# A hybrid decoder on one core: the second tile by halves ahead of routing, the last two expert pairs by halves into shared banks, and the sums over later keys in two parts ahead of a weight split

**Profile.** How to read it: one execution, slowest core, us unless ns; L and a number is a source line. 1 busy time by engine, 2 the same in 40 slices (tenths; PEclk the granted TensorE clock), 3 DMA queues, 4 the chain that set the end, 5 groups by cost and what they waited for, 6 DMA issues and landing times.

```text
span 746.2 us, 11713 instructions
## 1 busy us (share of the span) xinstructions
PE 721.7 (97%) x4960; PEld 553.9 (74%) x4960; DVE 412.4 (55%) x584; ACT 271.7 (36%) x371; POOL 163.8 (22%) x109
## 2 busy tenths in 40 slices
PE   8999999999999899999999999999999999999994
PEld 6998999999988644444489999999999865343441
DVE  5677456666485723443585745757564764243345
ACT  3565544545342111111257354555453320111122
POOL 2984695000020010000000448900001001010000
PEclk9999999999999999999999999999999999999998
DMA  8836575344489879999426467643437797799941
GB/s 334 301 122 206 191 253 183 115 136 148 137 370 351 321 292 397 421 420 421 166 69 257 147 195 246 201 168 113 170 113 285 310 402 288 313 422 420 421 181 58
DMA packets 30670, 187.78 MB, mean 252 GB/s; under 512 B 4052, under 2 KB 4632, under 8 KB 10008
## 3 DMA queue, kind: packets, MB, share of 16 engines
q1 hardware_dynamic: 24768, 173.03, 60.4%
q10 hardware_dynamic: 4120, 7.68, 3.1%
q0 software_dynamic: 1728, 6.29, 2.3%
HBM read 180.36 MB, written 3.15 MB: 246 GB/s over the span
## 4 chain that ended last, share of the span: by engine, by line
PE 82%; DVE 8%; POOL 5%; ACT 2%; DMA 2%; issue 1%; DVEq 0%; POOLq 0%; SPq 0%; ACTq 0%
PE ps L1768 15%; PE ps L1369 14%; PE ps L1371 13%; PE ps L1370 13%; PE ps L1809 8%; DVE w_lo L868 2%; PE ps L1600 2%; PE ps L1485 2%; PE ps L1824 2%; PE ps L1789 2%; PE ps L1825 2%; PE ps L1609 1%; PE ps L1739 1%; POOL full_turns L785 1%; ACT w_hi L491 1%; DMA pos_i<-positions 1%
## 5 line engine op out<-in xcount | busy, mean ns | idle before, releaser
L868 DVE TENSOR_TENSOR w_lo<-raw,w_hi 128x2048 fp32r<-128x2048 f32 x68 | 154.7, 2280 | 76.3 <-ACT w_hi L491 75.9
L1369 PE MATMUL ps<-hT_hi,w_lo 128*128 128x256 f32 x640 | 184.5, 288 | 0.0
L1370 PE MATMUL ps<-hT_lo,w_hi 128*128 128x256 f32 x640 | 180.9, 283 | 0.0
L1371 PE MATMUL ps<-hT_hi,w_hi 128*128 128x256 f32 x640 | 180.9, 283 | 0.0
L491 ACT ACTIVATE w_hi<-raw 128x2048 fp32r<-128x2048 f32 x68 | 121.0, 1785 | 160.7 <-PE ps L1371 147.5
L1369 PEld LDWEIGHTS ps<-hT_hi,w_lo 128*128 128x128 f32 x640 | 122.0, 191 | 3.1 <-issue 2.4
L1370 PEld LDWEIGHTS ps<-hT_lo,w_hi 128*128 128x128 f32 x640 | 122.1, 191 | 0.2
L1371 PEld LDWEIGHTS ps<-hT_hi,w_hi 128*128 128x128 f32 x640 | 122.1, 191 | 0.0
L1768 PE MATMUL ps<-ring,xg 128*64 128x512 f32 x512 | 112.7, 593 | 0.0
L1768 PEld LDWEIGHTS ps<-ring,xg 128*64 128x64 f32 x512 | 36.4, 137 | 71.1 <-issue 70.8
L1268 DVE TENSOR_TENSOR xt<-xt,ps 128x512 f32<-128x512 f32 x64 | 39.7, 681 | 78.0 <-PE ps L1825 77.4
(11 more groups left out here) (261 smaller groups left out, 1239.0 us busy)
## 6 DMA issues: line engine op xcount, KB each, us to landing
ring<-moe_weights SPq DMA_DIRECT2D x96, 1024.0 KB, 13.0
raw<-mix_weights SPq DMA_DIRECT2D x64, 1024.0 KB, 5.0
x_rows<-xt ACTq DMA_DIRECT2D x4, 512.0 KB
raw<-mix_weights SPq DMA_DIRECT2D x4, 384.0 KB, 4.5
cst<-constants ACTq DMA_DIRECT2D x1, 1083.0 KB, 5.9
xt<-x SPq DMA_DIRECT2D x2, 512.0 KB, 4.6
raw<-mix_weights SPq DMA_DIRECT2D x2, 512.0 KB, 10.8
out<-hn SPq DMA_DIRECT2D x2, 512.0 KB, 2.7
```

Source lines behind the costliest of these rows:

```text
L868: dve.tensor_tensor(lo[:, 0:width], raw[:, u % RAW_SLOTS, 0:width], hi[:, 0:width].bitcast(F32), ALU.subtract).then_inc(split_lo, 1)
L1369: pe.matmul(out_, lhs[1], rhs[0], start=start, stop=False, **kw)
L1370: pe.matmul(out_, lhs[0], rhs[1], start=False, stop=False, **kw)
L1371: return pe.matmul(out_, lhs[0], rhs[0], start=False, stop=stop, **kw)
```

**Starting point.**

| what | value |
|---|---|
| median of 3 runs | 747.76 us (747.35 to 748.85) |
| the profiled execution's own time | 748.16 us |
| its span | 746.2 us |
| mean granted TensorE clock | 0.991 |
| PE busy | 721.7 us, 97% of the span |
| DVE busy | 412.4 us, 55% |
| ACT busy | 271.7 us, 36% |
| POOL busy | 163.8 us, 22% |
| chain that ended last | PE 82%, DVE 8%, POOL 5%, ACT 2%, DMA 2%, issue 1% |

**Reference program.**

```python
def one_block(args):                       # stick-breaking attention, one block of queries
    z = jnp.einsum('bqhd,bkhd->bhqk', q_blk, k) * scale
    log_beta = jax.nn.log_sigmoid(z)
    log_one_minus = jnp.where(strict, jax.nn.log_sigmoid(-z), 0.0)
    after = lax.cumsum(log_one_minus, axis=3, reverse=True) - log_one_minus
    w = jnp.where(strict, jnp.exp(log_beta + after), 0.0)
    return jnp.einsum('bhqk,bkhd->bqhd', w, v)
...
for l in range(DEPTH):                     # DEPTH = 2
    h = rmsnorm(x, g_mix[l])
    x = x + hybrid_mixer(h, ...)           # merged @ w_out is its last product
    h = rmsnorm(x, g_ffn[l])
    x = x + hierarchical_moe(h, ...)       # top group, top 2 of its 4 experts; 16 experts in all
return rmsnorm(x, g_final)
```

**Modification.** Four parts. (1) The sums over later keys: `sb_c` is split into `sb_hi` (ScalarE) and `sb_lo` (VectorE), TensorE takes both parts as fp32r with `exact("later")` and `exact("ones")`, and the sums stand ahead of the spread of the latent norms; VectorE adds them ahead of the split `after(7)`. (2) Ahead of routing the second tile is added, transposed and taken in by halves, and the fillers change their numbers. (3) The last two pairs: results of the last pair go to the banks 0 and 1 and to buffers of their own, `down` of the sixth pair (counted from 0) is cut in two around `turn_hidden`, and both pairs' scatters accumulate in four shared banks, by halves of the columns, with one add to `xt` each. (4) The final squares, the output multiply and the stores go by halves, the stores on two queues.

```diff
 # (1) the sums over later keys
+                def upper_sb():                                            # ScalarE
+                    act.wait_ge(strict_ready, layer + 1)
+                    act.activation(sb_hi[:, :], sb_c[:, :], ACT.Copy).then_inc(sb_hi_ready, 1)
+                if layer:
+                    upper_sb()
                 if layer == 0:
                     ...
-                    for name in ("ident", "before", "ones"):
+                    for name in EXACT:
                         act.activation(exact(name), const(name), ACT.Copy)
+                    upper_sb()
                     act.wait_ge(angles_ready, 1)
...
                 dve.tensor_scalar(stat[:, 58:60], OV[:, 2:4], 1.0 / P, EPS, ALU.mult,   # VectorE
                                   ALU.add).then_inc(lat_var, 1)
+                dve.wait_ge(sb_hi_ready, layer + 1)
+                dve.tensor_tensor(sb_lo[:, :], sb_c[:, :], sb_hi[:, :].bitcast(F32), ALU.subtract).then_inc(sb_lo_ready, 1)
                 after(6)
...
-                after(7)
                 dve.wait_ge(after_full, layer + 1)
                 for z, lo, hi, _ in blocks:
                     ins = dve.tensor_tensor(two(sb_b[:, lo:hi]), z, two(sb_b[:, lo:hi]), ALU.add)
                 ins.then_inc(logw_ready, 1)
+                after(7)
                 after(8)
...
                 features("d0k")                                            # TensorE
+                pe.wait_ge(sb_lo_ready, layer + 1)
+                near, far = (sb_lo[:, 0:1024], sb_hi[:, 0:1024]), (sb_lo[:, 1024:1536], sb_hi[:, 1024:1536])
+                for i in range(2):
+                    bank_ = SC[:, i * 512:(i + 1) * 512]
+                    for part in range(2):
+                        pe.matmul(bank_, exact("later"), near[part][:, i * 512:(i + 1) * 512], start=part == 0, stop=False)
+                    for part in range(2):
+                        pe.matmul(bank_.rearrange("p (h t) -> p h t", t=SEQ)[:, :, P:SEQ], exact("ones"),
+                                  far[part][:, i * 256:(i + 1) * 256].rearrange("p (h t) -> p h t", t=P),
+                                  start=False, stop=part == 1)
+                for i in range(2):
+                    for part in range(2):
+                        ins = pe.matmul(TR[:, 512 * i:512 * i + 256], exact("later"), far[part][:, i * 256:(i + 1) * 256],
+                                        start=part == 0, stop=part == 1)
+                ins.then_inc(after_full, 1)
                 pe.wait_ge(diag_ready, layer + 1)
                 pe.matmul(OV, const("ones"), lat_diag[:, :, :].rearrange("p a b -> p (a b)"), start=True,
                           stop=True).then_inc(lat_spread, 1)
-                pe.wait_ge(strict_ready, layer + 1)
-                near, far = sb_c[:, 0:1024], sb_c[:, 1024:1536]
-                ...                                  # the same six products as f32 matmuls
                 tokens("d0v")
 # (2) ahead of routing
-                mixed(1, TR)                                               # VectorE
+                mixed(1, slice(0, 512), (mix_full, 2 * layer + 1))
+                mixed(1, slice(512, 1024), (mix_full, 2 * layer + 2))
...
-                turn_mixed(0)                                              # TensorE
-                project_out(3, 1).then_inc(mix_full, 1)
+                turn_mixed(0, (0, 1))
+                project_out(3, 1, done=mix_full)                           # signals each half
+                keep_busy(1)
+                turn_mixed(1, (0,))
                 pe.wait_ge(params_landed, 16)
                 quarter_logits(0)
-                keep_busy(3)
-                turn_mixed(1)
+                turn_mixed(1, (1,))
                 keep_busy(2)
                 ins = quarter_logits(1)
...
-                keep_busy(11)
+                keep_busy(18)
                 pe.wait_ge(hot_ready, layer + 1)
...                                                                         # the ranks
-                keep_busy(4)
+                keep_busy(8)
 # (3) the last two pairs, TensorE
+                        elif p == PAIRS - 1:
+                            more = extra_passes(pe, layer)
+                            down(p - 1, (0,))
+                            turn_hidden(p)
+                            down(p - 1, (1,))
                         elif p >= 1:
                             down(p - 1)
-                    more = extra_passes(pe, layer)
-                    turn_hidden(PAIRS - 1)
-                    scatter(PAIRS - 2)
                     turn_selection(PAIRS - 1)
-                    down(PAIRS - 1)
-                    scatter(PAIRS - 1)
+                    down(PAIRS - 1, (0,))
+                    scatter_last(PAIRS - 2, 0)
+                    down(PAIRS - 1, (1,))
+                    scatter_last(PAIRS - 1, 0)
+                    scatter_last(PAIRS - 2, 1)
+                    scatter_last(PAIRS - 1, 1)
...
+                    def scatter_last(p, n):
+                        last = p == PAIRS - 1
+                        lo, hi, to_token = (y_lo_last, y_hi_last, selT_last) if last else (y_lo, y_hi, selT)
+                        pe.wait_ge(selT_ready, r * PAIRS + p + 1)
+                        pe.wait_ge(y_ready, 2 * (r * PAIRS + p) + n + 1)
+                        for t in range(TILES):
+                            name = f"last_{2 * n + t}"
+                            bank_ = fill_bank(name) if last or name == "last_3" else fill(name)
+                            cols = slice(n * 512, (n + 1) * 512)
+                            pe.matmul(bank_, to_token[:, t, :], lo[:, cols], start=not last, stop=False)
+                            ins = pe.matmul(bank_, to_token[:, t, :], hi[:, cols], start=False, stop=last)
+                            if last:
+                                ins.then_inc(fill_full, 1)
 # (3) the last two pairs, VectorE
-                    scattered(PAIRS - 2)
-                    low_y(PAIRS - 1)
-                    scattered(PAIRS - 1)
+                    for i in range(4):
+                        n, t = divmod(i, 2)
+                        cols = slice(n * 512, (n + 1) * 512)
+                        if i < 2:
+                            half = slice(i * 512, (i + 1) * 512)
+                            dve.wait_ge(y_hi_ready, 2 * (r + 1) * PAIRS - 1 + i)
+                            dve.tensor_tensor(y_lo_last[:, half], Y_LAST[:, half], y_hi_last[:, half].bitcast(F32),
+                                              ALU.subtract).then_inc(y_ready, 1)
+                        bank_ = filled(f"last_{i}")
+                        dve.tensor_tensor(xt[:, t, cols], xt[:, t, cols], bank_, ALU.add).then_inc(fills_taken, 1)
 # (4) the end
+            for i in range(4):                                             # ScalarE
+                n, t = divmod(i, 2)
+                cols = slice(n * 512, (n + 1) * 512)
+                act.wait_ge(fills_taken, DEPTH * N_FILLS - 3 + i)
+                act.activation(hn[:, t, cols], xt[:, t, cols], ACT.Square,
+                               accum_out=stat[:, 8 + i:9 + i]).then_inc(squares_ready, 1)
+            act.wait_ge(out_ready, 3)
+            act.dma_start(out[P:SEQ, 0:512], hn[:, 1, 0:512]).then_inc(out_stored, 16)
...
+            dve.wait_ge(squares_ready, 2 * TILES * DEPTH + 4)              # VectorE
+            dve.tensor_tensor(stat[:, 0:2], stat[:, 8:10], stat[:, 10:12], ALU.add).then_inc(stat_summed, 1)
+            dve.wait_ge(stat_summed, 1)
+            dve.tensor_scalar(stat[:, 2:4], stat[:, 0:2], 1.0 / D_MODEL, EPS, ALU.mult, ALU.add).then_inc(stat_summed, 1)
             dve.wait_ge(rstd_ready, 2 * DEPTH + 1)
             for t in range(TILES):
-                ins = dve.scalar_tensor_tensor(out=hn[:, t, :], ...)
-                ins.then_inc(out_ready, 1)
+                for n in range(2):
+                    cols = slice(n * 512, (n + 1) * 512)
+                    dve.scalar_tensor_tensor(out=hn[:, t, cols], ...).then_inc(out_ready, 1)
```

More of the change, by code:

```diff
@@ L71 @@
     FILLS += [f"rows{_p + 1}_{_b}" for _b in range(2)] if FETCHED <= _p + 1 < PAIRS else []
-FILLS += [f"scatter{_p}_{i}" for _p in (PAIRS - 2, PAIRS - 1) for i in range(4)]
+FILLS += [f"last_{i}" for i in range(4)]
 FILL_INDEX = {name: i for i, name in enumerate(FILLS)}
@@ L130 @@
 QUARTER = P // 4
+EXACT = ("ident", "before", "ones", "later")
 DVE_LAYER_STEPS = 42
@@ L182, in build @@
     rstd_row, row_at = place("rstd_row", [P, SEQ])
-    exact_cst, _ = place("exact_cst", [P, 3, P], F32R)
+    exact_cst, _ = place("exact_cst", [P, 4, P], F32R)
     stat, _ = place("stat", [P, 64])
@@ L193, in build @@
     sb_c, _ = place("sb_c", [P, 1536], F32, gates_at + 12288)
+    sb_hi, _ = place("sb_hi", [P, 1536], F32R, gates_at)
+    sb_lo, _ = place("sb_lo", [P, 1536], F32R, gates_at + 12288)
     lat_hi, _ = place("lat_hi", [P, 3, SEQ], F32R, gates_at + 18432)
@@ L228, in build @@
```

(93 more changed lines are left out.)

**Predicted.** TensorE was taken to bound the kernel, so only its own stream or waits count. Terms 2.8 + 1.5 + 2.6 + 2.8 + 3.2 + 1.0 = 13.9 us gave 747.8 - 13.9 = 733.9 us; predicted 734.0, range 730.5 to 739.0.

**Effect.** New time over old: 0.9839, so faster.

The change made the kernel faster: 737.38 us (median of 4 runs, 736.40 to 738.01) against 748.31 us for the kernel before beside it (747.35 to 751.72). The ratio is 0.9839, with a 95% interval of 0.9806 to 0.9872. The profiled execution took 737.51 us, its span is 735.7 us, 10.5 us shorter than the 746.2 us of before. The measured time lies inside the predicted range, 3.4 us above the point. The gain is 1.6%: clear of the noise, but under 2%.

A forecast was written before the change was run, and what follows sets the result against it.

The forecast's parts named there:

- The sums: Sums over later keys, moved into a wait: 2.8 us over both layers plus 1.5 us of layer 0's wait.
- the added 128x1536 split: One split per layer on ScalarE and VectorE, claimed to fall into their waits and add no work ahead of TensorE.
- The clock: After the ranks: longer fillers close idle stretches before the clock's fall, 1.4 us a layer, 2.8 us in both.
- Routing by halves: Second tile's add and transposes by halves bring the logits about 1.3 us earlier, 2.6 us in both layers.
- The last pairs: Shared banks halve four adds of 2.47 us and put scatters under splits: 1.6 us a layer, 3.2 us.
- The end: Final squares by halves and the output multiply, stored by halves on two queues, give 1.0 us.
- The strongest way to end slower: Waits between last pairs' halves drop the clock, 14 us; the added split delays weight splits, 4 us: 752 us; slower 0.02.

**Why the range held and which terms failed.**

The cause of the measured 10.9 us (748.31 to 737.38) is that TensorE's stream lost work and idle time in two places: the sums over later keys, 4.9 us, and the low clock at the experts' gather, 2.9 us. Those two and the routing by halves, 1.5 us, make 9.3 us of the 10.5 us by which the span fell.

- The sums were forecast at 1.4 us a layer for the cheaper matmuls and 1.5 us for the wait in layer 0, 4.3 us. From the last matmul of the projection ahead of them to the third of the one behind, TensorE took 3.35 us less in layer 0 and 1.57 us less in layer 1, together 4.9 us. With the sums put back alone the kernel took 744.4 us, and the same stretches were 3.3 and 1.6 us longer. The mechanism held, and the matmuls' own price too: in layer 0 the sums took 3.26 us before (57.92 to 61.18) and 1.88 us after (56.02 to 57.90), since a plain f32 matmul of 512 columns cost 0.86 us from start to start and each of the two fp32r parts 0.23 us. (The forecast had 0.21 us, from a count of 38 in 8 us that held short transposes and matmuls only partly inside.) What was a little low is the rest: the wait, which from matmul to matmul was 1.7 us, and 0.3 and 0.2 us around the spread of the latent norms, which the forecast had at nothing.
- The prediction took the added 128x1536 split as work that falls into waits of ScalarE and VectorE and costs TensorE nothing. In the trace of the new kernel that holds: `sb_lo` was done at 55.32 us, 0.7 us before TensorE came to it. It failed in two other traces, with the sums alone changed and with the short fillers put back into the new kernel: there TensorE waited 2.40 us for `sb_lo` in layer 0. So the 3.35 us of layer 0 hang on an overlap of VectorE and GpSimd; where it was the slow one, the stretch took 6.14 us (6.44 before) and 7.23 us.
- The clock was forecast at 2.8 us. The gather went from 5.24 and 5.50 us to 3.93 and 3.94 us, 2.9 us. With the fillers alone added to the kernel before it took 745.3 us, and both gathers ran at a granted clock of 1.00; with the short fillers put back into the new kernel, the clock fell to 0.51 in one layer and not in the other. What TensorE did ahead of the fall was to stand idle 1.5 us ahead of the ranks and 0.3 to 0.5 us ahead of the gather. The Trainium skill, "TensorE: Matmul & The Clock Gate", Part 1, says that the throttled state is the default and activity releases it, and that the moment of the release differs from run to run. The traces agree as far as they go: four of six gathers with the short fillers ran in part at the lower level, 1.2 GHz, and none of ten with the long ones.
- Routing by halves was forecast at 1.3 us a layer, 2.6 us in all, and gave 0.70 and 0.77 us, 1.5 us: this term was too large. The second half of the tile was added at 599.04 us, but its transposes came only behind the sixteen small logit matmuls of the first tile, at 599.43 us, and VectorE stood idle for them. By these rows that is 0.39 us of the missing 0.5 to 0.6 us a layer; no run tested it. The rows are of the kernel after:

```profile
598.35 0.69 DVE L1156 TENSOR_TENSOR xt<-xt,ps 128x512 f32<-128x512 f32 x1 [0.15 <-PE ps L1440]
598.85 0.64 PE L1761 MATMUL ps<-hTf,all_params 128*32 128x128 f32 x16
...
599.43 0.66 PE L1752 MATMUL ps<-cst,xt 128*128 128x128 f32 x4
...
600.12 0.69 DVE L1168 TENSOR_TENSOR hTf<-ps,cst 128x512 f32<-128x512 f32 x1 [0.47 <-PE ps L1752]
```

- The last pairs are the step that failed. The prediction said that four adds in a row of 2.47 us follow the last pair and that shared banks halve them, 1.6 us in each layer. But before the change those adds already ran beside the scatters: the last scatter started at 736.43 us and the last add ended at 737.83 us, 1.4 us later, and after the change it is 1.25 us (726.56 and 727.81). What bounds this stretch is TensorE's own `down` and scatters, whose number the change leaves as it was. Only TensorE's waits between them could go, and they did, 1.15 and 0.88 us. These rows of TensorE's timeline of the kernel before show them in layer 0 (0.81 us for the adds to free a bank, 0.29 us for `y_lo`) and the last scatter of layer 1:

```profile
365.52 0.50 PE L1824 MATMUL ps<-y_lo,selT 128*128 128x512 f32 x1 [0.81 <-DVE xt L1268]
...
371.43 0.50 PE L1824 MATMUL ps<-y_lo,selT 128*128 128x512 f32 x1 [0.29 <-DVE y_lo L1275]
...
736.43 0.40 PE L1825 MATMUL ps<-y_hi,selT 128*128 128x512 f32 x1
```

Against that the register read, moved ahead of `down` behind short matmuls, cost 0.80 and 0.62 us, which the prediction had left out. What was left is 0.6 us in place of 3.2. With the last pairs and the end put back the kernel took 739.4 us, 2.0 us more than the new kernel, where this term and the next together would have asked for 4.2. With the read alone moved behind `down`, the stretch from gate and up to the last scatter was 0.79 and 0.61 us shorter.

- The end was forecast at 1.0 us and gave 0.7 us.
- Two things outside the sum nearly cancelled. The start of the program was 0.74 us later in the profiled execution, in code that the change doesn't touch: among TensorE's first matmuls two of 512 columns took 1.67 us where they had taken 1.02. The rest of the mixer was 0.6 us shorter.
- The strongest way to end slower had two parts. A clock that falls in the waits between the halves of the last pairs did not come about: those waits are under 0.1 us, apart from the register read, and the granted clock stayed at 1.00. An added split that comes late did, at 2.40 us in layer 0, but not in the trace of the new kernel.

So the terms that were too large (2.6 us in the last pairs, 1.1 in the routing, 0.3 at the end) were made good in part by the sums, and the rest lay within the range. That the time stayed under its upper end, 739.0 us, was luck as well: the four runs of the new kernel lie between 736.4 and 738.0 us, but with the register read alone moved, two of four took 743.1 and 744.0 us, and with the short fillers, which explain 1.6 us in the trace, all six took 741.7 us or more.

What stays open: why TensorE stands idle ahead of the first transposes of layer 1 for 0 us in some executions and up to 2.1 us in others, ended by issue or by an add that was already done; how often a run of the final kernel falls into the slow overlap of VectorE and GpSimd in layer 0; and whether that overlap is behind the 743 and 744 us with the read moved, of which there is no trace. The four runs of the final kernel lie within 1.6 us, those of the same kernel with the read moved within 8.8 us. Whether the transposes of the second half ahead of the logits would give the missing part of the routing term wasn't tried.

**What to carry to other kernels.**

Before booking a shorter VectorE step at the end of a stage, look at what ended last there: adds that run beside TensorE's matmuls are worth only the part that hangs over the last one. Book the cost of a register read by what stands ahead of it: behind a long run of matmuls it was free, behind short ones it cost 0.6 to 0.8 us. Fillers in the two dependency waits ahead of the dense gather were worth 2.9 us in the trace, and they can be tried alone, as a change of two numbers. Before calling added work free because it falls into a wait, look at several executions: here the spare time was 0.7 us in one and a wait of 2.4 us stood in its place in others.

**What the runs showed of the hardware that was not expected.**

- In layer 0 VectorE and GpSimd ran in one of two overlaps. In one, a split of 128x2048 took 2.92 us, the mask in two parts 2.60 us, and GpSimd's second and third 128x1024 multiply 2.77 and 4.34 us. In the other these took 4.27, 4.04, 4.70 and 4.69 us, and `sb_lo` came 2.4 us late. The two kinds part some 17 us earlier: in the two late traces VectorE's split near 25 us started 1.4 to 1.5 us behind the GpSimd operation beside it, in the six others at most 0.9 us. The Trainium skill, "GPSIMD Engine Reference", section 1, says that GpSimd shares its SBUF interfaces with VectorE, with contention for VectorE instructions with two SBUF inputs. The trace agrees: both slow VectorE operations have two, and the one between them, which reads one of its inputs from PSUM, took 1.81 us in either overlap.
- A granted clock that falls is not certain even with nearly the same idle stretches. The new kernel with short fillers stood idle 1.57 us ahead of the ranks and 0.51 us ahead of the gather in layer 0 and kept 1.00; in layer 1 it was 1.49 and 0.50 us, and the clock fell to 0.51. Behind a wait of 2.40 us in layer 0 it fell to 0.50 in one of two traces.
- Reading two registers on TensorE's queue cost 0.72 and 0.53 us of idle time where the matmuls just ahead were two of 128 columns, 0.33 us together, and none where eight of 0.23 us stood ahead.
